# Two softmax branches of a hybrid decoder layer, with queries on the partitions

**Profile.** How to read it: one execution, slowest core, us unless ns; L and a number is a source line. 1 busy time by engine, 2 the same in 40 slices (tenths; PEclk the granted TensorE clock), 3 DMA queues, 4 the chain that set the end, 5 groups by cost and what they waited for, 6 DMA issues and landing times. The chain is left out here.

```text
span 1341.9 us, 17682 instructions
## 1 busy us (share of the span) xinstructions
PE 1290.1 (96%) x6162; PEld 1024.8 (76%) x6162; DVE 591.0 (44%) x973; ACT 683.1 (51%) x1245; POOL 701.3 (52%) x571
## 2 busy tenths in 40 slices
PE   7999999998999999999999999999899999999998
PEld 6878878775677788887888787877666778888876
DVE  5895443675241322223349837247643313222221
ACT  6675323675454645445456653247645355544531
POOL 3768412473242467676457763136533325767662
PEclk9999999998999999999999999899999999999999
DMA  7644311221122244344365442112211223444432
GB/s 232 163 126 116 97 40 32 56 63 48 47 63 55 72 110 110 102 112 116 94 165 158 107 121 70 26 47 58 61 47 48 63 48 94 110 102 112 104 115 86
DMA packets 209887, 120.78 MB, mean 90 GB/s; under 512 B 9736, under 2 KB 200328, under 8 KB 209800
## 3 DMA queue, kind: packets, MB, share of 16 engines
q1 hardware_dynamic: 209800, 119.66, 34.1%
HBM read 107.04 MB, written 6.29 MB: 84 GB/s over the span
## 5 line engine op out<-in xcount | busy, mean ns | idle before, releaser
L1720 POOL TENSOR_TENSOR w_lo<-w_raw,w_hi 128x512 fp32r<-128x512 f32 (+1 forms) x400 | 501.8, 1260 | 583.0 <-ACT w_hi L1193 521.0
L771 PE MATMUL dense<-h_hi,w_hi 128*128 128x512 f32 (+1 forms) x1176 | 493.9, 420 | 5.5 <-ACT probs L1366 3.0
L771 PE MATMUL dense<-h_lo,w_hi 128*128 128x512 f32 (+1 forms) x1176 | 462.3, 393 | 0.0
L771 PE MATMUL dense<-h_hi,w_lo 128*128 128x512 f32 (+1 forms) x1160 | 455.1, 392 | 0.0
L771 PEld LDWEIGHTS dense<-h_hi,w_hi 128*128 128x128 f32 x1176 | 224.8, 191 | 68.3 <-issue 16.3
L1193 ACT ACTIVATE w_hi<-w_raw 128x512 fp32r<-128x512 f32 (+1 forms) x401 | 232.0, 585 | 64.9 <-PE dense L771 64.7
L771 PEld LDWEIGHTS dense<-h_lo,w_hi 128*128 128x128 f32 x1176 | 225.3, 192 | 44.8 <-issue 5.8
L771 PEld LDWEIGHTS dense<-h_hi,w_lo 128*128 128x128 f32 x1160 | 220.4, 190 | 47.8
L1476 DVE TENSOR_TENSOR sig<-dense,x_rstd_row 128x512 f32<-128x512 f32 x48 | 33.2, 692 | 207.7 <-issue 118.4
L1251 ACT ACTIVATE sig<-sig 128x512 f32<-128x512 f32 x48 | 30.3, 632 | 123.2 <-DVE sig L1476 123.2
L1478 DVE TENSOR_TENSOR raw<-dense,x_rstd_row 128x512 f32<-128x512 f32 x80 | 54.8, 685 | 57.2 <-PE dense L771 24.3
(11 more groups left out here) (297 smaller groups left out, 2059.9 us busy)
## 6 DMA issues: line engine op xcount, KB each, us to landing
w_raw<-in_w_in SPq DMA_DIRECT2D x292, 256.0 KB, 2.8
w_raw<-in_w_out SPq DMA_DIRECT2D x32, 256.0 KB, 2.8
x_scratch<-v_dil SPq DMA_DIRECT2D x16, 256.0 KB, 3.5
w_raw<-in_w_mem_kv SPq DMA_DIRECT2D x16, 256.0 KB, 2.8
v_dil<-x_scratch SPq DMA_DIRECT2D x16, 256.0 KB, 2.7
turned<-normed SPq DMA_DIRECT2D x48, 64.0 KB, 2.4
inv_den<-o_norm SPq DMA_DIRECT2D x48, 64.0 KB, 2.3
silu_z<-in_mem SPq DMA_DIRECT2D x4, 512.0 KB
```

What stands on the lines that cost most here:

```text
L771: return nc.tensor.matmul(o, lhsT, rhs, start=start, stop=stop, skip_group_check=True)
L1720: pool.tensor_tensor(w_lo[:, g % SPLIT_SLOTS, c], w_raw[:, g % RAW_SLOTS, c], f(w_hi[:, g % SPLIT_SLOTS, c]), ALU.subtract).then_inc(w_lo_ ...
```

**Timings so far.**

| | us |
|---|---|
| median of three | 1339.75 |
| lowest, highest | 1339.38, 1342.85 |
| the profiled execution's own time | 1343.98 |
| its span in the profile | 1341.9 |
| TensorE (PE) busy | 1290.1 (96%) |
| ScalarE (ACT) busy | 683.1 (51%) |
| GpSimd (POOL) busy | 701.3 (52%) |
| VectorE (DVE) busy | 591.0 (44%) |
| mean granted TensorE clock | 0.981 of full speed |

**Computes.**

```python
def forgetting_attention(q, k, v, log_f):
    ...
        s = jnp.einsum('bqhd,bkhd->bhqk', qb, kb, preferred_element_type=F32) - Fk[..., :n * Q_BLOCK]
        ...
        p = jax.nn.softmax(jnp.where(valid, s, -jnp.inf), axis=-1)
        outs.append(jnp.einsum('bhqk,bkhd->bqhd', p.astype(v.dtype), vb))

def memory_cross_attention(q, km, vm):
    s = jnp.einsum('bqhd,bmhd->bhqm', q, km, preferred_element_type=F32) * HEAD_DIM ** -0.5
    p = jax.nn.softmax(s, axis=-1)
    return jnp.einsum('bhqm,bmhd->bqhd', p.astype(vm.dtype), vm)

# in hybrid_layer: four heads of 64 channels in each branch
    h = rms_norm(x, ln_g)
    u = jnp.einsum('bsd,de->bse', h, w_in)
    ...
    y_fx = jnp.einsum('bsc,cd->bsd', o_fx * jax.nn.silu(z_fx), w_br_fox)
    y_mm = jnp.einsum('bsc,cd->bsd', o_mm * jax.nn.silu(z_mm), w_br_mem)
    ...
    return x + jnp.einsum('bsd,de->bse', merged, w_out)
```

**Change tried.** In the memory and forget branches a step "rs" computes the scores of a block of queries, on the partitions, against all their keys, once; VectorE takes the negated row maxima and ScalarE the exponentials with the maximum as bias, and their row sums. "rd" divides the probabilities by the sums, "rt" turns them by TensorE in 128x128 blocks and copies them out of PSUM, and "rv" multiplies them with 64 columns of values for both heads of a pair, into the two halves of one bank. Attention steps are grouped into units that `dense` doesn't break up. The dilated branch's row maxima move into the stage of the value projections, the memory tokens' squaring and scaling into the stage before that, and the dilated branch's later steps are dealt in a new order. The forget biases are kept as a rounded part and a rest, both fed by one product.

```diff
-OUT_BANK = {DIL: (0, 1, 2, 0), MM: (0, 1, 2, 0), FOX: (1, 2, 0, 1)}
-N_ATT = {DIL: (4, 4), MM: (2, 2), FOX: (3, 4)}
+OUT_BANK = (0, 1, 2, 0)
+DIL_CHUNKS = 4
+BLOCKS = {MM: (((0, 0, 2), (1, 2 * P, 2)), ((2, 0, 2), (3, 2 * P, 2))),
+          FOX: (((3, 0, 4),), ((2, 0, 3), (0, 3 * P, 1)), ((1, 0, 2),))}
...
+    def maxima():
+
+        for p in range(2):
+            for c in range(0, DIL_CHUNKS, 2):
+                yield [("row", DIL, 2 * p + e, c + i) for i in range(2) for e in range(2)]
+        yield from [room()] * ROOM
+        yield [("max", DIL)]
+
+    def room():
+        return [("room",)]
+
+    def stick_breaking():
+        order = [(p, j) for p in range(2) for j in reversed(range(TT))]
+
+        def both(kind, s):
+            return [(kind, *order[s], e) for e in range(2)]
+
         for s in range(len(order) + 2):
             if s < len(order):
-                yield ("col", b, *order[s])
-            for _ in range(min(2, len(later))):
-                yield later.pop(0)
+                yield both("sb_z", s) + both("sb_soft", s)
             if s >= 2:
-                yield ("pv", b, *order[s - 2])
-                h, c = order[s - 2]
-                if c == cols - 1:
-                    yield ("fin", b, h)
-                    later += [("inv", b, h), ("fin2", b, h)]
-                    if h % 2:
-                        later.append(("pair", b, h // 2))
-        yield from later
+                yield both("sb_pv", s - 2) + ([("pair", SB, order[s - 2][0])] if order[s - 2][1] == 0 else [])
+            if 1 <= s <= len(order):
+                yield from ([step] for step in both("sb_sum", s - 1))
+            if s < len(order):
+                yield both("sb_plus", s)
+                yield from [room()] * (TT - 1 - order[s][1])
+
+    def dilated():
+
+        b = DIL
+        order = [(p, c) for p in range(2) for c in range(DIL_CHUNKS)]
+        later = []
+        for s in range(len(order) + 1):
+            if s < len(order):
+                p, c = order[s]
+                yield [("col", b, 2 * p + e, c) for e in range(2)]
+            for e in range(2):
+                for _ in range(min(2, len(later))):
+                    yield [later.pop(0)]
+                if s >= 1:
+                    p, c = order[s - 1]
+                    h = 2 * p + e
+                    yield [("pv", b, h, c)]
+                    if c == DIL_CHUNKS - 1:
+                        yield [("fin", b, h)]
+                        later += [("inv", b, h), ("fin2", b, h)]
+                        if e:
+                            later.append(("pair", b, p))
+        yield from ([step] for step in later)
+
+    def by_rows(b):
+
+        order = [(p, i) for p in range(2) for i in range(len(BLOCKS[b]))]
+
+        def both(kind, s):
+            return [(kind, b, *order[s], e) for e in range(2)]
+
+        for s in range(len(order) + 1):
+            if s >= 1:
+                yield both("rd", s - 1) + both("rt", s - 1)
+            if s < len(order):
+                yield both("rs", s)
+            if s >= 1:
+                p, i = order[s - 1]
+                yield both("rv", s - 1) + ([("pair", b, p)] if i == len(BLOCKS[b]) - 1 else [])
 
...
+        weight = sum(map(len, others))
...
-            while given * places < len(others) * done:
-                steps.append(others[given])
-                given += 1
+            while given * places < weight * done:
+                unit = others.pop(0)
+                steps.extend(unit)
+                given += len(unit)
...
-    dense([new(kind, DIL, i) for kind in "qk" for i in range(6)], [("room",), ("x_sum",)] + [("room",)] * 13 + [("mem_square",)], lag=2)
-    dense([new(*t) for t in (("v", DIL, 0), ("v", DIL, 1), ("v", DIL, 2), ("v", DIL, 3), ("mk", MM, 0), ("v", DIL, 4),
-                             ("mk", MM, 1), ("v", DIL, 5), ("mv", MM, 0), ("z", DIL, 0), ("mv", MM, 1), ("z", DIL, 1))],
-          [("mem_scale",), ("room",)] + [("mem_t", c) for c in range(4)] + [("room",)] * 18, lag=2)
+    dense([new(kind, DIL, i) for kind in "qk" for i in range(6)],
+          [room(), [("x_sum",)]] + [room()] * 7 + [[("mem_square",)]] + [room()] * 2 + [[("mem_scale",)]] + [room()] * 2, lag=2)
+    dense([new(*t) for t in (("v", DIL, 0), ("v", DIL, 1), ("v", DIL, 2), ("mk", MM, 0), ("v", DIL, 3), ("v", DIL, 4),
+                             ("mk", MM, 1), ("v", DIL, 5), ("z", DIL, 0), ("mv", MM, 0), ("z", DIL, 1), ("mv", MM, 1))],
+          [[("mem_t", c)] for c in range(4)] + [room()] * 5 + [*maxima()], lag=2)
     dense([new("f", FOX)] + pair_of("q", SB) + pair_of("k", SB) + pair_of("v", SB) + pair_of("z", SB)
           + pair_of("z", MM) + pair_of("q", MM) + pair_of("k", FOX),
-          [*scores(DIL), *scores(SB)] + [("room",)] * ROOM_AT_END)
+          [*dilated(), *stick_breaking()] + [room()] * ROOM_AT_END)
     dense(pair_of("q", FOX) + pair_of("v", FOX) + pair_of("z", FOX) + [new("g", DIL, dt) for dt in range(KT)],
-          [*scores(MM), *scores(FOX)])
+          [room(), *by_rows(MM), *by_rows(FOX)])
...
+                    elif kind == "rs":
+                        b, p, i, e = s[1:]
+                        if e == 0:
+                            continue
+                        both = [(e_, rows_of(e_), R[score_ring.slot(("rs", b, p, i, e_))]) for e_ in range(2)]
+                        qk_there("q", b, p)
+                        qk_there("mk" if b == MM else "k", b, p)
+                        for e_ in range(2):
+                            wait(pe, score_ring.before(("rs", b, p, i, e_)))
+                        qh, ql = q_of[b]
+                        kh, kl = k_of[b]
+                        key_tile = p + k_first[b]
+                        for n, (qt, at, parts) in enumerate(BLOCKS[b][i]):
+                            queries, keys = slice(qt * P, (qt + 1) * P), slice(0, parts * P)
+                            for part in range(3):
+                                for e_, r_, o_ in both:
+                                    last = mm(o_[:, at:at + parts * P], (ql if part == 2 else qh)[r_, p, queries],
+                                              (kl if part == 1 else kh)[r_, key_tile, keys], start=n == part == 0)
+                                    if b == MM and n == 1 and part == 2:
+                                        last.then_inc(rs_done.sem, 1)
+                        if b == FOX:
+                            once(f_low.of(0))
+                            for e_, r_, o_ in both:
+                                h = 2 * p + e_
+                                for qt, at, parts in BLOCKS[b][i]:
+                                    mm(o_[:, at:at + parts * P], pick[:, h:h + 1].to_broadcast((P, P)), forget_r[:, 0:parts * P])
+                                    last = mm(o_[:, at + qt * P:at + parts * P], rc(IDENT), rc(M_BAND), stop=True)
+                                last.then_inc(rs_done.sem, 1)
+                    elif kind == "rt":
+                        b, p, i, e = key = s[1:]
+                        o = (A0, A1)[e]
+                        wait(pe, out_ring[1 + e].before(s))
+                        pe.wait_ge(*rs_divided.of(key))
+                        for n in range(sum(parts for _, _, parts in BLOCKS[b][i])):
+                            last = nc.tensor.transpose(o[:, n * P:(n + 1) * P],
+                                                       probs[:, probs_ring.slot(key), n * P:(n + 1) * P], ident)
+                        last.then_inc(rt_done.sem, 1)
+                    elif kind == "rv":
+                        b, p, i, e = s[1:]
+                        if e == 0:
+                            continue
+                        keys = [(b, p, i, e_) for e_ in range(2)]
+                        if i == 0:
+                            wait(pe, out_ring[0].before((b, p)))
+                        for key in keys:
+                            pe.wait_ge(*rt_kept.of(key))
+                        once(v_ready.of(tile_at["mv" if b == MM else "v", b, p]))
+                        v = vm if b == MM else vt
+                        blocks = [(qt, at + k * P, k) for qt, at, parts in BLOCKS[b][i] for k in range(parts)]
+                        for n, (qt, at, k) in enumerate(blocks):
+                            for e_, key in enumerate(keys):
+                                last = mm(O[rows_of(e_), qt * P:(qt + 1) * P], v[:, k, p, 2 * e_, :],
+                                          turned_probs[turned_probs_ring.slot(key)][:, at:at + P], start=i == n == 0)
+                                if n == len(blocks) - 1:
+                                    last.then_inc(rv_done.sem, 1)
...
+                    elif kind == "rs":
+                        b, p, i, e = key = s[1:]
+                        h = 2 * p + e
+                        wait(act, probs_ring.before(key))
+                        act.wait_ge(*rs_max.of(key))
+                        for qt, at, parts in BLOCKS[b][i]:
```

(122 more changed lines are left out.)

101 lines of the change are left out of this document (27 added, 74 removed).

**Forecast.** The prediction took TensorE to bound the kernel: 1339.75 us, less 13 us of its work, plus 3 us of new waits, less 5 us for an ended wait, gives 1325 us. Range 1309 to 1337 us, 8 chances in 10.

**Effect.** The edit hardly moved the run time (-0.47%).

The changed kernel takes 1333.71 us, median of five (1332.03 to 1337.08), against 1339.65 us for the kernel before beside it: ratio 0.9953, 95% interval 0.9936 to 0.997. It is faster by 0.5%, some 6 us, where 15 us were forecast. Its profiled execution took 1337.08 us, with a span of 1335.1 us.

A forecast was written before the change was run, and what follows sets the result against it.

The forecast's parts named there:

- TensorE sets the time in this stage: Where the change acts, TensorE's work counts nearly in full; it is busy 1290.1 us of the 1341.9 us span.
- TensorE's work falls by 13 us: Memory and forget branches: 10 + 4.5 - 8 = 6.5 us less TensorE work a layer, 13 us in two.
- The 10 us a layer for the removed maxima, subtractions and masks: Removed maxima pass, subtractions, second forget masks and turning of maxima: about 4 us for memory, 6 us for forget.
- the other two terms: Per layer: value products as head pairs save 4.5 us; 72 added turns of 128x128 cost 8 us.
- New waits of 3 us: The chain maximum, exponential, division hides in some 4.5 us of other TensorE work; new waits 3 us in all.
- The earlier scaling of the memory tokens: Before the memory tokens' transposes: should end a wait of 2.6 us a layer, 5 us.
- The way to end slower: Each of 20 steps waits 0.9 us before turning: 18 us waits, 4 us clock, 1349 us; slower by over 0.3%: 0.07.

The follow-up runs named there:

- the new softmaxes alone: Changed kernel with moved steps put back and dilated and stick-breaking steps dealt singly in their old order: 1349.29 us, ratio 1.0056 to the kernel before.
- the old places: Changed kernel with dilated maxima, memory tokens' squaring and scaling, and value tiles put back; new units and softmaxes kept: 1337.31 us, ratio 0.9966 to the kernel before.

**Why the prediction was wrong.**

The main cause of the measured outcome: in the memory and forget softmaxes TensorE's work did shrink, but the turns of probabilities (their transposes, 40 steps in all) waited for a division that stood in VectorE's list behind work of other tiles which was itself waiting. These waits were 25.7 us in 22 of the turns, and cost further time at half clock behind them. With the division moved up in VectorE's list, and every other engine's instructions and order kept, they were 6.6 us and the kernel took 1309.1 us in place of 1333.7. What made the change faster nevertheless was its other part, the dealing of the dilated and stick-breaking steps in units and in a new order: the new softmaxes alone took 1349.3 us, 0.6% more than the kernel before, and with the new dealing 1337.3 us. Most of that is clock: ahead of the softmax stages the 1 us windows lack 20.4 us to full speed in the one and 10.2 us in the other, the same as in the kernels before and after the change.

Point by point:

- TensorE sets the time in this stage: right. Once its waits were gone, its saving came through in the time.
- TensorE's work falls by 13 us: right in kind, and on the small side. With the division early the stage's busy time fell from 134.4 and 135.9 us to 126.2 us in each layer, together 17.8 us, of which 1.7 us is one stretch less at half clock. The turns cost what was read for other transposes: eight 128x128 blocks and a product took 349.82 - 348.71 = 1.11 us, so 0.11 us each. The value products of head pairs cost 0.25 us a block where 0.30 us was taken, some 2 us a layer. The 10 us a layer for the removed maxima, subtractions and masks was an estimate without a row for its parts; with the other two terms as measured, the 8 us saved a layer leaves some 10 us for it.
- New waits of 3 us: this is the step that failed. They were 25.7 us. The forecast gave the chain of maximum, exponential and division about 4.5 us of TensorE's work to hide in, and took VectorE to be free because it was under half busy. The chain does fit: in the step that was read the exponentials ended 3.6 us after the scores began, and TensorE came to the turn only 7.7 us after they began (354.15 - 2.97 - 343.47). The division began 5.3 us after the exponentials. With the division early the same step's division ended 2.9 us before TensorE came to the turn. With division and turn together put later in the plan, by two empty steps, 23.9 us of waits stayed, and the time was 1337.2 us; so the distance wasn't the cause.
- Waits already there: the forecast left them out. TensorE had waited for 6.8 us a layer in this stage (2.9 us at the longest), mostly for ScalarE's work on other tiles; after the change 0.8 us of those was left. This is why waits of 25.7 us raised the idle time of the two stages by 13.6 us only.
- The earlier scaling of the memory tokens ends a wait of 2.6 us a layer, 5 us in all: wrong. The scaling was in time, but the transposes now waited for 5.6 us, against 5.1 us, until VectorE had copied the ones before out of their bank. Ahead of the longest of these waits, 2.6 us, VectorE was at a projection tile's normalisation and rotation: the order of its list again. Putting this move and that of the dilated maxima back together gave 1337.3 us, not clearly apart from 1333.7.
- The new dealing of the dilated and stick-breaking steps had no term in the sum. It was worth 12 us (1349.3 to 1337.3).
- The way to end slower was a wait of 0.9 us in each of 20 steps, because the chain was too long, and a fall of the clock; 1349 us. For the new softmaxes alone the time came to that, 1349.3 us, but the agreement is chance: the waits were 26.1 us in place of 18, and they come from the order of the list and not from the chain's length.

The two profiled executions add up as follows. In the softmax stages TensorE's busy time fell by 11.5 us and its idle time rose by 13.6 us; the stretches ahead of them became 9.6 us shorter, which their clock accounts for; the rest grew by 0.7 us. Together that is 6.8 us.

The clock: after the idle time of 2.97 us projection products followed every 0.42 us, which is half speed (1.2 GHz), as against 0.23 us. In the run without the division, which has all the same turns and no wait ahead of one over 1.4 us, the granted clock of the stage was 1.00. The Trainium skill, page "TensorE: Matmul & The Clock Gate", section "Part 4: PE-mode transpose", says that transposes don't count as busy in the way that other products do. If these turns lowered the clock, it would have to show in that run; with 72 turns a layer among the projection products it does not.

**What to carry to other kernels.**

The busy share of an engine says nothing on when it takes up a given instruction. Ahead of a new dependency of the bottleneck engine on another one, list what stands before it in that engine's order and what each of those waits for; the wait follows that list, and putting producer and consumer later together did not help here. When one plan feeds all engines, place a step where its input becomes ready on the engine that does it, not beside the step that uses it: here one moved step was worth 25 us, twice what the rewriting of the softmaxes was forecast to save. And read a mean granted clock below 1 in narrow windows before giving it a cause: it can be a few stretches at half speed, and an edit elsewhere can add or take some.

**What the runs showed of the hardware.**

- Idle times of TensorE of up to 3 us cost about a third more here than they last. Between the kernel with the late and the one with the early division the two stages' idle time fell by 18.7 us, and their busy time by 6.3 us with the same instructions. Half clock is 3.4 us of the 6.3; the rest is not explained.
- Value products of two heads, 128x64 each and side by side in the array's columns, with float32 operands, took 0.25 us for 128 queries and 128 keys of both. The 128-column product of one head took 0.86 us for 512 queries, 0.22 us for 128. Two heads at once thus cost little more than one in this form.
- A granted clock of 0.91 as the mean of 20 us, in the dilated branch with the old dealing, is full speed with a stretch of 3 to 4 us at 0.50 in it. Each such stretch costs 1.7 us. One came right behind an idle time of 2.97 us, at 354 us of the changed kernel; another, with the new dealing and the old places, at 217 us, where the profile shows TensorE busy without a gap since 178 us.
- In the first layer's dilated branch these falls came within 2 us of the end of a group of twelve pairs of score products (64 rows by 128 columns, a pair every 0.23 us). There are four such groups: behind three of them the clock fell with the new softmaxes alone, and behind one with the new dealing and the old places. In the changed kernel it was three again, so the kind of product does not decide alone; what does is not shown.
